# Matmuls of 512 columns into a bank, each issued as two of 256

### Which function is being tuned?

```python
def first_block(x, mem, positions, ...):          # one layer, 256 tokens of 1024
    h = rmsnorm(x, mix_norm_g)
    proj = h @ w_in                               # 1024 -> 2560 + 3 gates of 1024
    ...                                           # heads normed, rope
    o_a = moba_attention(qa, ka, va) @ w_branch_moba
    o_d = dilated_attention(qd, kd, vd) @ w_branch_dil
    o_m = memory_attention(qm, mk, mv) @ w_branch_mem
    merged = gates[0] * o_a + gates[1] * o_d + gates[2] * o_m
    x = x + merged @ w_out
    h2 = rmsnorm(x, ffn_norm_g)
    u = causal_depthwise_conv(h2 @ w_ffn_up, ffn_conv_w, ffn_conv_b)
    u_gate, u_val = jnp.split(u, 2, axis=-1)
    return x + (jax.nn.silu(u_gate) * u_val) @ w_ffn_down      # 2816 -> 1024

def _swiglu(x, w_in, w_out):
    gate, up = jnp.split(x @ w_in, 2, axis=-1)    # 1024 -> 2 * 2816
    return (jax.nn.silu(gate) * up) @ w_out       # 2816 -> 1024

def _hybrid_mixer(h, layer, w_in, ...):
    qa, ka, va, zb, xbc, dtb, qc, kc, vc, gpre = jnp.split(h @ w_in, SPLIT_POINTS, axis=-1)
    o_a = _diff_attention(qa, ka, va, ...)
    o_b = _mamba2(zb, xbc, dtb, ...)
    o_c = _stick_breaking(qc, kc, vc)
    proj = jnp.einsum('bsrc,rcd->bsrd', jnp.stack([o_a, o_b, o_c], axis=2), w_branch)
    gates = jax.nn.sigmoid(gpre + gate_bias)
    return jnp.einsum('bsrd,bsrd->bsd', gates, proj) @ w_out

def second_block(x, ...):                         # two layers
    for l in range(2):
        x = _layernorm(ALPHA * x + 0.5 * _swiglu(x, ffn1_w_in[l], ffn1_w_out[l]), ...)
        x = _layernorm(ALPHA * x + _hybrid_mixer(x, l, ...), ...)
        x = _layernorm(ALPHA * x + 0.5 * _swiglu(x, ffn2_w_in[l], ffn2_w_out[l]), ...)
    return x

def reference(x, ...):
    return second_block(first_block(x, ...), ...)
```

### What does the change do?

A helper `columns` stands between the product functions and the matmul. A matmul that starts or stops an accumulation is issued as before. Any other is issued in steps of 256 columns of its output with the same stationary block, so one of 512 columns becomes two, and one of 256 columns stays one. The order of the products, the operands and the semaphores stay as they are; the instruction that signals is the second of the two.

```diff
--- before.py
+++ after.py
@@ -845,25 +845,33 @@
 
                 return [a.rearrange("p (k n) -> p k n", n=n) for a in (stage_high_of(z, i), stage_lo[i])]
 
+            def columns(out_, stat, mov, first, last):
+
+                if first or last:
+                    return pe.matmul(out_, stat, mov, start=first, stop=last)
+                for n in range(0, out_.shape[-1], TOK):
+                    mm = pe.matmul(out_[:, n:n + TOK], stat, mov[:, n:n + TOK], start=False, stop=False)
+                return mm
+
             def product(out_, stat, mov, first, last):
 
-                pe.matmul(out_, stat[0], mov[0], start=first, stop=False)
-                pe.matmul(out_, stat[0], mov[1], start=False, stop=False)
-                return pe.matmul(out_, stat[1], mov[0], start=False, stop=last)
+                columns(out_, stat[0], mov[0], first, False)
+                columns(out_, stat[0], mov[1], False, False)
+                return columns(out_, stat[1], mov[0], False, last)
 
             def high_products(out_, stat, mov, weights, first):
 
-                pe.matmul(out_, stat[0], mov[0], start=first, stop=False)
+                columns(out_, stat[0], mov[0], first, False)
                 if weights is stat:
-                    pe.matmul(out_, stat[0], mov[1], start=False, stop=False)
+                    columns(out_, stat[0], mov[1], False, False)
                 else:
-                    pe.matmul(out_, stat[1], mov[0], start=False, stop=False)
+                    columns(out_, stat[1], mov[0], False, False)
 
             def low_product(out_, stat, mov, weights, last):
 
                 if weights is stat:
-                    return pe.matmul(out_, stat[1], mov[0], start=False, stop=last)
-                return pe.matmul(out_, stat[0], mov[1], start=False, stop=last)
+                    return columns(out_, stat[1], mov[0], False, last)
+                return columns(out_, stat[0], mov[1], False, last)
 
             def wait_xT(event, t=T - 1, g=1):
 
```

### What did one profiled run look like?

One profiled execution on the slowest core, in us unless ns is written; L12 is line 12 of the kernel. 1 busy time (PEld: TensorE's weight loads), 2 busy tenths in 40 slices (PEclk: granted clock), 3 DMA queues, 4 the chain that ended last, 5 costly groups with the idle time before them and its releaser, 6 DMA issues.

```text
span 1959.8 us, 34975 instructions
## 1 busy us (share of the span) xinstructions
PE 1944.8 (99%) x13994; PEld 1778.1 (91%) x13994; DVE 1393.9 (71%) x2098; ACT 1096.5 (56%) x1763; POOL 147.7 (8%) x149
## 2 busy tenths in 40 slices
PE   9999999999999999999999999999999999999998
PEld 7889899899988989889989989998889988999996
DVE  7887798746566786788876666657688578886655
ACT  6686576534444688567544444444568757753442
POOL 1200000000000003700000000000000470000000
PEclk9999999999999999999999999999999999999999
DMA  8534557545745545545645745575454564464563
GB/s 288 172 132 150 164 193 236 193 149 193 263 150 173 171 149 156 192 154 167 217 132 194 258 167 172 193 261 173 148 167 138 173 194 151 159 207 152 193 215 127
DMA packets 273018, 354.69 MB, mean 181 GB/s; under 512 B 10339, under 2 KB 226173, under 8 KB 272893
## 3 DMA queue, kind: packets, MB, share of 16 engines
q1 hardware_dynamic: 271549, 348.71, 53.9%
q0 software_dynamic: 1344, 4.23, 0.7%
HBM read 351.83 MB, written 1.08 MB: 180 GB/s over the span
## 4 chain that ended last, share of the span: by engine, by line
PE 88%; DVE 7%; ACT 3%; issue 1%; DMA 1%; DVEq 0%; SPq 0%; ACTq 0%
PE ps L856 24%; PE ps L858 17%; PE ps L865 17%; PE ps L860 7%; PE ps L866 7%; PE ps L850 3%; PE ps L852 3%; PE ps L851 3%; DVE ring_r L2035 2%; PE ps L1397 1%; ACT ring_hi L1522 1%; DVE conv_s L2550 1%; PE ps L1111 1%; PE ps L1327 1%; PE ps L1354 1%
## 5 line engine op out<-in xcount | busy, mean ns | idle before, releaser
L2035 DVE TENSOR_TENSOR ring_r<-ring,ring_hi 128x1024 fp32r<-128x1024 f32 x602 | 730.9, 1223 | 363.3 <-ACT ring_hi L1522 361.9
L1522 ACT ACTIVATE ring_hi<-ring 128x1024 fp32r<-128x1024 f32 x602 | 631.3, 1059 | 547.7 <-PE ps L865 337.7
L856 PE MATMUL ps<-xT_hi,ring_hi 128*128 128x256 f32 x2784 | 662.4, 280 | 0.5 <-DVE tok L2541 0.5
L858 PE MATMUL ps<-xT_r,ring_hi 128*128 128x256 f32 x2784 | 652.9, 277 | 0.0
L856 PEld LDWEIGHTS ps<-xT_hi,ring_hi 128*128 128x128 f32 x2784 | 523.4, 188 | 13.9 <-issue 12.4
L858 PEld LDWEIGHTS ps<-xT_r,ring_hi 128*128 128x128 f32 x2784 | 523.5, 188 | 0.4
L865 PE MATMUL ps<-xT_hi,ring_r 128*128 128x256 f32 x2784 | 374.5, 277 | 0.0
L865 PEld LDWEIGHTS ps<-xT_hi,ring_r 128*128 128x128 f32 x2784 | 343.2, 188 | 0.0
L2804 POOL TENSOR_TENSOR small<-small,const 128x1 f32<-128x1 f32 (+3 forms) x31 | 38.2, 1234 | 1761.9 <-DVE small L2479 1244.3
L860 PE MATMUL ps<-ring_hi,tok_r 128*128 128x512 f32 x344 | 134.0, 389 | 0.0
L856 PE MATMUL ps<-ring_hi,xT_hi 128*128 128x512 f32 x328 | 131.4, 401 | 1.1 <-DVE tok_r L2035 0.9
(11 more groups left out here) (382 smaller groups left out, 2780.6 us busy)
## 6 DMA issues: line engine op xcount, KB each, us to landing
ring<-in_w_mix_in SPq DMA_DIRECT2D x88, 1024.0 KB, 5.2
ring<-in_ffn_w_in SPq DMA_DIRECT2D x80, 1024.0 KB, 5.1
ring<-in_ffn_w_out SPq DMA_DIRECT2D x44, 1024.0 KB, 4.9
ring<-in_w_branch SPq DMA_DIRECT2D x24, 1024.0 KB, 5.3
ring<-in_w_ffn_up SPq DMA_DIRECT2D x22, 1024.0 KB, 5.1
ring<-in_w_in SPq DMA_DIRECT2D x21, 1024.0 KB, 5.2
ring<-in_w_ffn_down SPq DMA_DIRECT2D x11, 1024.0 KB, 4.9
ring<-in_w_mix_out SPq DMA_DIRECT2D x8, 1024.0 KB, 5.8
```

The source lines that it names most:

```text
L856: pe.matmul(out_, stat[0], mov[0], start=first, stop=False)
L858: pe.matmul(out_, stat[0], mov[1], start=False, stop=False)
L1522: act.activation(half_of(high_of(s), s, q), half_of(ring[:, s % SLOTS, :], s, q), ACT.Copy).then_inc(w_hi, 1)
L2035: return dve.tensor_tensor(lo, whole, hi.bitcast(F32), ALU.subtract)
```

### How fast was the old version?

| | us |
|---|---|
| median of 3 runs | 1966.94 |
| lowest and highest run | 1963.70 and 1968.92 |
| profiled execution | 1961.62 |
| its span in the profile | 1959.8 |
| PE busy, matmuls | 1944.8 (99%), 13,994 instructions |
| PE busy, weight loads | 1778.1 (91%), 13,994 instructions |
| VectorE busy | 1393.9 (71%) |
| ScalarE busy | 1096.5 (56%) |
| PE's share of the chain that ended last | 88% |

### Faster or slower?

Run time went up by 1.2%.

The changed kernel takes 1989.02 us (median of 4 runs, 1989.01 to 1989.07) against 1966.96 us before (median of 4). The ratio is 1.0122, with a 95% interval of 1.0108 to 1.0137.

What follows compares the result with a forecast made beforehand. TensorE was taken to bound the kernel where the change acts; 2,700 splits x (226.3 - 226.7) ns = -1 us, and nothing else moves, so 1966 us, range 1959 to 1974, within 0.3% with chance 0.71.

Steps and rivals of the forecast that it cites:

- That TensorE bounds the stretch, at full clock: Down projection, 1120 to 1160 us: TensorE busy all 40.00 us at clock 1.00, VectorE 24.26 us, ScalarE 20.33 us.
- The pace of 512 columns, 226.7 ns: Down projection before: two starts 4.08 us apart, 18 matmuls on, so 226.7 ns for each matmul of 512 columns.
- The pace of a pair, 2 x 113.1 ns: Loop at 1240 to 1280 us: 356 matmuls of 256 columns in 40 us, so 226.3 ns for two, weight loads included.
- the 5 us that the forecast allowed: Reading error of 2 ns on each pace, or 5 us either way over the split matmuls.
- That a 512-column matmul has no fixed cost which halves would double: Single matmuls: 389 ns long with 512 columns against 277 ns with 256, claimed to be the extra columns alone.
- The count, 2,700 splits: Whole kernel: about 2,850 matmuls have 512 columns, about 170 of them first or last, so 2,700 are split.
- The way to the other side, instruction fetch at 3 ns a product and 1975 us: Written-out split products: fetching 5,400 more instructions costs 3 ns per split product, total 1975 us; chance of slower 0.14.

### Why was the prediction wrong?

**The forecast.** It was 1966 us, no change, within 1959 to 1974. Measured were 1989.02 us against 1966.96, 22 us or 1.2% more.

**The main cause.** Every matmul brings a weight load of its own (16,682 of each), and a load of 128 stationary columns takes some 110 ns, about as long as a stream of 256 (113). Under 512 columns it was hidden; under 256 it no longer is, and the pairs are slowed by it. With the split pairs' stationary block cut to 64 columns, and the same 16,682 matmuls, the kernel took 1970.92 us instead of 1989.02, and the intervals of the split products fell from 24.2 us above before to 5.4. With 120 columns instead of 128 the pairs of the down projections fell from 240.7 to 236.5 ns. With the 512 columns cut at 384 instead of 256, so that one part is much shorter than its load, the kernel took 2118.53 us. The unsplit matmuls with 64 stationary columns took 1967.67 us, no different from before: there the load was hidden. So the split costs 22.1 us with 128 stationary columns and 3.3 with 64. Fewer stationary columns also mean fewer partitions written, and no run separates the two; the cut at 384 leaves the writing as it is and still costs 129.5 us more.

**That TensorE bounds the stretch, at full clock: right.** PE is busy for 40.00 of 40 us in the down projections before and after, at granted clock 1.00, and VectorE and ScalarE keep their times.

**The pace of 512 columns, 226.7 ns: right in the down projections.** Their mean was 228.5 ns, and all products that were split had 230.5 (619.6 us / 2,688).

**The pace of a pair, 2 x 113.1 ns: the step that failed.** It was read from a loop of the up projection, 356 matmuls in 40 us, and carried over to the new halves, because those matmuls load weights each time as well. The new pairs took 239.5 ns a pair on average, 240.7 in the down projections: 9.0 ns more for each split, 24.2 us in all, against the 5 us that the forecast allowed. The loop shows the best pace of 256 columns and not the one that every stretch gets. The prediction took half of the loop's matmuls for pairs on one stationary block; two thirds are (the two high products of each three), so the likeness was closer than it said and still did not carry the pace over. The trace of before had another pace: PE's matmuls in a feature product of the mixer, start us and us first,

```profile
655.15 0.28 PE L856 MATMUL ps<-xT_hi,ring_hi 128*128 128x256 f32 x1
...
657.04 0.99 PE L865 MATMUL ps<-xT_hi,ring_r 128*128 128x256 f32 x7
```

16 matmuls in 1.89 us, 118.1 ns each. Such stretches were to be priced in: 2 x 118.1 - 226.7 = 9.5 ns a pair, or 25.5 us for 2,688. That this is close to the measured 24.2 us is in part luck, as the pairs ran at 239.5 ns and the whole matmuls at 230.5.

**That a 512-column matmul has no fixed cost which halves would double: wrong in the same place.** The argument compared the lengths of single matmuls, 389 and 277 ns, and these hold only the columns. The weight load is such a cost: it comes with each matmul whatever its columns, and it stands in another row. Loads were recorded for 40.00 of 40 us in the loop of 256 columns and for 33.15 under 512. The prediction used that row to show that the loads are included, and did not ask how long one load is beside its stream. That the row is full proves no limit either: with loads of 64 columns in the pairs it was recorded for 39.91 of 40 us, and the matmuls ran at 113.3 ns.

**The count, 2,700 splits: right.** It was 2,688.

**The way to the other side, instruction fetch at 3 ns a product and 1975 us: the right side by the wrong cause.** The kernel with 64 stationary columns in the pairs issues the same 40,351 instructions as the changed one and lost 18.1 of the 22.1 us. Nor would a price for each added instruction explain the cut at 384, with the same count and 129.5 us more.

**What stays open.** A load of 128 columns does not by itself make 120 ns: feature products with a load as long run at 113.3 or 117.7 ns, the pairs of the down projections at 120 in the changed kernel and in four variants of it that keep both lengths. Putting the halves in another order (1984.37 us), taking the stationary block from the ring (1991.43 us), swapping both operands' places (1986.53 us) and writing one half of the bank only (1983.58 us) all left these pairs at about 240 ns. The pairs whose stationary block is the layer's input kept 235.4 of their 237.5 ns when the load was halved (231.9 before the split), so some 3.5 of their 5.6 ns are not the load's.

### What carries over to other kernels?

Before a matmul is cut into shorter ones, compare the stream of a part with the weight load that each part brings: in this kernel 128 stationary columns want some 110 ns, as long as 256 moving columns. 512 columns hide the load, 256 sit on the edge, and a part of 128 costs about twice its stream (117 ns, an estimate from the cut at 384, where the stream is 57). The length of one load is what to look at, from two loads of different width, and not the busy share of the weight-load row, which was full with loads of 128 columns and with loads of 64. And a pace that is borrowed from another stretch of the trace should be taken as the spread over all stretches of that shape, not as the best of them.

### What did the runs show of the hardware that was not expected?

A long row of equal matmuls holds one pace to its end and keeps it or changes it only at an interruption, and the pace can differ between runs of the same instructions. The first up projection, 1,056 matmuls of 256 columns, ran at 356 in 40 us in the profiled execution of before ("240 to 280 us"). In the kernel with 64 stationary columns in its unsplit matmuls, which leaves that loop as it was, it ran at 342:

```profile
240.00:280.00 40.00, 40.00 (x342) 40.00 (x341) 34.23 (x56) 26.49 (x36) 0.00 (x0) 1.00 0.58 188
```

It ran at 342 in the changed kernel too, and at 355 in those with another order, with 120 stationary columns and with one half written. The two paces are 113.3 and 117.7 ns, and 1,056 x 4.4 ns is 4.6 us. The 19 runs of before beside the experiments fall into two bands, 4 of them at 1961.41 to 1963.03 us and 15 at 1965.45 to 1968.47; that the bands are this loop at its two paces fits in size, but it was not shown. The kernel with the halves in another order has two bands as well, 1981.79 and 1982.49 us, 1986.24 and 1987.17 us. The changed kernel's four runs lie within 0.06 us, and its trace has the slower pace.

The pairs of the down projections keep to such paces too: 120 ns a matmul with 128 stationary columns, 117.8 with 120, 113.3 with 64. The products of 512 columns vary by less of their length: 226.7 ns in most down projections of before, and 231.1 ns on average in those of the kernel with 64 stationary columns unsplit.
